# Where the second layer's remaining 24 gate products stand: all in the prompt attention, one or two per head

### What does this kernel compute?

```python
h = _rmsnorm(x, norm_mix[l])
qkv_a, z_a, a_a, b_a, qkv_b, u_c, gate_logits = _split_cols(h @ w_in[l])
o_a, ... = _deltanet(...)
o_b, wins_new = _dilated_branch(qkv_b, pos0, prompt, wins0)     # the windowed attention
o_c, pool_new = _pool_branch(u_c, ...)
gates = sigmoid(gate_logits).reshape(B, T, N_BRANCH, D_MODEL)
merged = gates[0] * (o_a @ wb_a) + gates[1] * (o_b @ wb_b) + gates[2] * (o_c @ wb_c)
x = x + merged @ w_out[l]
x = x + _peer(_rmsnorm(x, norm_ffn[l]), ...)                     # experts, most of the time
```

### What was edited?

For the second layer, unit `u` of the prompt attention now holds product `u + u//2` where `u` is even, and that one and the next where `u` is odd: 24 products in 16 units. The samples' attention then has none (`gates_left` is 0) and GpSimd's stores move along. The first layer has the same products at the same places as before.

```diff
@@ class GateRun
+    def under_prompt(self, u):
+
+        if self.per == 2:
+            return [2 * u, 2 * u + 1]
+        return [u + u // 2, u + u // 2 + 1][0:1 + u % 2]
+
+    def done_under_prompt(self):
+
+        return 1 + max(self.under_prompt(4 * SLOTS - 1))
@@ window_prompt, GpSimd
-            for i in range(len(units) - 1):
+            for i in range(gates.run.done_under_prompt() // gates.run.per - 1):
                 gates.store(pool, i)
@@ window_prompt, TensorE
                 if u:
-                    gates.project(pe, gates.run.per * u)
+                    gates.project(pe, gates.run.under_prompt(u)[0])
                 turn(u, 1)
-                if gates.run.per == 2:
-                    gates.project(pe, 2 * u + 1)
+                for v in gates.run.under_prompt(u)[1:]:
+                    gates.project(pe, v)
                 turn(u, 2)
@@ window_prompt, ScalarE
                         if u:
-                            gates.copy(act, gates.run.per * u)
+                            gates.copy(act, gates.run.under_prompt(u)[0])
                         if u + 1 < len(units):
                             exps(u + 1)
-                    elif q == 1 and gates.run.per == 2:
-                        gates.copy(act, 2 * u + 1)
+                    elif q == 1:
+                        for v in gates.run.under_prompt(u)[1:]:
+                            gates.copy(act, v)
@@ window_samples
-    first_gate = gates.run.per * 4 * SLOTS
+    first_gate = gates.run.done_under_prompt()
@@ window_samples, GpSimd
-            for i in range(4 * SLOTS - 1, GATE_UNITS - 1):
+            for i in range(first_gate // gates.run.per - 1, GATE_UNITS - 1):
                 gates.store(pool, i)
```

### What did one profiled run look like?

One profiled execution on the slowest core, in us unless ns is written; L12 is line 12 of the kernel. 1 busy time (PEld: TensorE's weight loads), 2 busy tenths in 40 slices (PEclk: granted clock), 3 DMA queues, 4 the chain that ended last, 5 costly groups with the idle time before them and its releaser, 6 DMA issues. The chain is left out here.

```text
span 5142.3 us, 49431 instructions
## 1 busy us (share of the span) xinstructions
PE 4519.4 (88%) x16888; PEld 2619.9 (51%) x16888; DVE 3045.3 (59%) x7331; ACT 1218.3 (24%) x3081; POOL 1575.5 (31%) x1418
## 2 busy tenths in 40 slices
PE   8899999999999777779999997999998987777777
PEld 6866677755444333334457856776544443222222
DVE  6523323247777799975556423322577778999655
ACT  2211211022222233331112212110222222333211
POOL 0412000024344444443311411000344444444343
PEclk9999999999999999999999999999999999999988
DMA  2223242249999999999952123431799999999998
GB/s 108 83 85 112 73 146 102 96 186 414 415 415 408 418 420 415 411 414 419 413 218 99 50 83 115 151 118 72 281 419 417 412 413 418 420 415 410 417 413 346
DMA packets 246812, 1444.85 MB, mean 281 GB/s; under 512 B 25888, under 2 KB 64544, under 8 KB 93280
## 3 DMA queue, kind: packets, MB, share of 16 engines
q0 software_dynamic: 176608, 1263.35, 60.2%
q1 hardware_dynamic: 68224, 177.12, 9.4%
q10 hardware_dynamic: 1728, 1.22, 0.1%
HBM read 1412.27 MB, written 49.44 MB: 284 GB/s over the span
## 5 line engine op out<-in xcount | busy, mean ns | idle before, releaser
L2983 PE MATMUL ps<-early,diag 128*128 128x512 f32 (+1 forms) x3816 | 1810.0, 622 | 381.3 <-ACT diag L2891 380.9
L2773 POOL DMA_INDIRECT early<-in_peer,ids x980 | 1103.0, 1125 | 1437.7 <-PE ps L2983 1334.8
L2815 DVE SCALAR_TENSOR_TENSOR early<-early,rows 128x1024 f32<-128x1024 f32 x980 | 1185.9, 1223 | 483.1 <-DMA early<-in_peer,ids 479.9
L2983 PEld LDWEIGHTS ps<-early,diag 128*128 128x128 f32 (+1 forms) x3816 | 704.4, 192 | 1415.7 <-issue 781.0
L2891 ACT ACTIVATE diag<-consts_sb,weight 128x128 f32<-128x128 f32 (+1 forms) x1120 | 384.4, 389 | 706.0 <-DVE weight L2827 692.1
L1316 PE MATMUL ps<-hT,gate_ring 128*128 128x288 f32 (+2 forms) x1536 | 400.7, 416 | 6.9 <-ACT gate_out L1328 3.4
L2880 ACT ACTIVATE gel<-dot 128x2 f32<-128x2 f32 x576 | 117.3, 204 | 1179.1 <-DVE early L2815 986.8
L1316 PEld LDWEIGHTS ps<-hT,gate_ring 128*128 128x128 f32 x1536 | 282.5, 194 | 117.6 <-issue 27.3
L2983 PE MATMUL ps<-late,diag 128*128 128x512 f32 (+1 forms) x520 | 257.2, 640 | 75.6 <-ACT diag L2891 75.5
L2913 PE MATMUL ps<-late 128*128 128x320 f32 (+2 forms) x1024 | 251.8, 399 | 0.0
L2913 PEld LDWEIGHTS ps<-late 128*128 128x128 f32 x1024 | 189.7, 190 | 74.3 <-issue 28.7
(11 more groups left out here) (392 smaller groups left out, 5622.1 us busy)
## 6 DMA issues: line engine op xcount, KB each, us to landing
gate_ring<-in_in_gate POOLq DMA_DIRECT2D x48, 512.0 KB, 4.3
slot<-in_w_branch SPq DMA_DIRECT2D x16, 1152.0 KB, 5.2
ring<-in_in_delta SPq DMA_DIRECT2D x8, 2048.0 KB, 8.7
late<-in_peer_query SPq DMA_DIRECT2D x32, 512.0 KB, 7.9
early<-in_peer,ids POOLq DMA_INDIRECT x980, 15.3
slot<-gate_rows SPq DMA_DIRECT2D x16, 864.0 KB, 7.1
slot<-in_in_pool SPq DMA_DIRECT2D x6, 2048.0 KB, 10.5
gate_ring<-in_in_gate SPq DMA_DIRECT2D x24, 512.0 KB, 10.5
```

Source lines behind the costliest of these rows:

```text
L2773: pool.indirect_dma_start(place(q), None, table_rows, bass.IndirectOffsetOnAxis(ap=ids[:, n, c:c + 1], axis=0)).then_inc(s.pair[PLACE[q]], 16)
L2815: nc.vector.scalar_tensor_tensor(out=up, in0=up, scalar=1.0, in1=rows[:, n, :], op0=ALU.mult, op1=ALU.mult, accum_out=dot[:, i % 2, k:k + ...
L2983: ins = nc.tensor.matmul(g.ps[0:r, 2 * (n % 2) + m, :], diag[:, (SUMMED[q] - 1) % DIAGS, 0:r], place(q)[:, D + m * 512:D + (m + 1) * 512], ...
```

### What were the times without the change?

| | before |
|---|---|
| median time | 5138.15 us |
| profiled execution: time / span | 5144.07 / 5142.3 us |
| TensorE busy | 4519.4 us, 88% |
| VectorE busy | 3045.3 us, 59% |
| ScalarE busy | 1218.3 us, 24% |
| mean granted TensorE clock | 0.968 |
| all gate products (line 1316) | 1536 matmuls, 400.7 us |
| prompt attention of layer 1 | about 3105 to 3237 us of the span |
| samples' attention of layer 1 | about 3237 to 3287 us |

### What was expected?

Both attention stages were taken as chains of TensorE alternating with VectorE and ScalarE, TensorE busiest. The terms 13 - 4 - 11 + 3 gave about +1 us, hence 5139 us, range 5128 to 5149.

### What happened to the run time?

About level: a run takes 0.17% more time than it did.

| | before | after |
|---|---|---|
| median time (20 runs each) | 5137.17 us | 5145.56 us |
| lowest to highest | 5125.86 to 5140.40 | 5139.48 to 5150.34 |
| profiled execution: time / span | 5144.07 / 5142.3 us | 5145.24 / 5143.4 us |
| prompt attention, layer 1 | 129.99 us | 139.63 us |
| samples' attention, layer 1 | 50.34 us | 46.74 us |

The ratio of the times is 1.0017, 95% interval 1.0011 to 1.0023: the change costs 5.7 to 11.8 us, about 8.4, which is within 0.2% and all the same clear of the noise. The first grew by 9.6 us and the second gave back only 3.6.

A forecast was written before the change was run, and what follows sets the result against it.

The forecast's parts named there:

- The four terms of the sum: Prompt attention 13 us longer, 4 back from its clock; samples' attention 11 shorter, 3 lost to its clock: about +1 us.
- The samples' attention gets shorter by about 11 us at full clock, half of the moved work coming back as waits.: Samples' attention: eight products, 22.5 us of TensorE, leave; about half returns as waits, so about 11 us shorter.
- a wait come back at each of eight places: Samples' attention: at each removed product a wait like 1.56 us, or a little less than one product, returns.
- That stage, then with gaps, may lose about 3 us to the clock.: Samples' attention: with gaps left by the moved products, it may lose about 3 us to TensorE's clock.
- strongest way to end slower: Samples' attention mostly at half clock, its 20 us of matmuls doubled, no prompt clock returned: 5151 us; over 0.2% slower 0.12.
- The prompt attention gets longer by about 13 us at full clock.: Prompt attention: second products in odd units, partly hidden in waits, add about 13 us.
- The two narrow odd units: Prompt attention: a second product has nothing to hide behind there and costs about 2.4 us in each.
- the four middle units: Prompt attention: the second product hides mostly, but later transposition and copy leave about 1.2 us net for each.
- Some 4 us of the prompt attention's clock loss comes back.: Prompt attention, clock granted at 0.92 on average: with fewer idle gaps some 4 us may come back.

### Why the prediction came near and where its sum went wrong

The forecast was 5139 us and no measurable change; the kernel took 5145.56 us against 5137.17, ratio 1.0017 (1.0011 to 1.0023). The time lies in the range of 5128 to 5149 and within 0.2%, but the change is a real loss of about 8 us, not of 1. The four terms of the sum (13 and 11 us for the moved work in its two places, 4 and 3 us for the clock in them) came out at about 14.5, 10.8, 2.5 and 7.2. All four missed in the same direction, by 1.5, 0.2, 1.5 and 4.2 us, so nothing cancelled: the result lies in the range because the range reached 10 us up.

The main cause: the change moves eight gate products (22.5 us of TensorE) from a stage where they cost about 11 us to one where they cost about 14.5, and it takes from the first stage, the samples' attention, the work that kept TensorE's clock up. Of the 8.4 us, 3.7 are the dearer place and 4.7 are the clock (7.2 us more lost in the samples' attention, some 2.5 regained in the prompt attention). The samples' attention became 3.6 us shorter (50.34 to 46.74), not 11, because its granted clock fell from 0.96 to 0.74 behind waits of 3.2 to 3.8 us for VectorE. With filler matmuls (results not used) in those waits and most of the second half of the cached values loaded early, the same stage took 40.73 us at a clock of 0.92; with the early load alone it took 47.26 at 0.71. Here and below, a clock loss is what groups of matmuls took beyond their durations at full clock, and a time at full clock is the measured time less that loss.

Point by point:

- "The samples' attention gets shorter by about 11 us at full clock, half of the moved work coming back as waits." The size is right. Without the time lost to the low clock it is 48.9 us before (50.34 less 1.4) and 38.1 after (46.74 less 8.6): 10.8 us. That 38.1 is worked out; the nearest run, with fillers and early load, measured 40.73, of which 2.9 us was still low clock. The 48.9 is from one trace: with fillers in the prompt attention of the kernel before, the samples' attention took 50.59 us with only about 0.5 of low clock, as TensorE waited there for gate weights and cached values, so the gain at full clock lies between 10.8 and about 12 us. The places are not those of the forecast, which had a wait come back at each of eight places. Three products had hidden nearly whole: ahead of the first scores and of the first transposition of each pair of units the waits grew from 0.81, 0.77 and 0.97 us to 3.18, 3.69 and 3.77. At the five other places 0 to 1.35 us of wait came back. That these also add up to half is luck.
- "That stage, then with gaps, may lose about 3 us to the clock." This is the step that went wrong, and no row stood behind its 3 us: the stage lost 7.2 us more than before (8.6 against 1.4). The forecast's own strongest way to end slower named it, with mostly half clock for the stage, and gave it too little weight. Its price there was not worked through either: doubling 20 us of matmuls adds 20 us, not the 11 that would just cancel the gain. Measured, the stage's matmuls are 21.3 us at full clock and about half of the stretch was at the lower level.
- Not seen at all: the load of the second half of the cached values is issued only behind the second values product, and the third values product, which needs it, can start no sooner than 11 to 12 us after that. A stage that is otherwise fast meets it. With fillers in the samples' attention and no early load the third values product waited 3.45 us for it and the stage stopped at 45.0 us. In the changed kernel that wait is 1.35 us; with the early load alone it was still 1.01 us, for ScalarE, and the stage was no shorter, so the load explains almost nothing of the measured outcome.
- "The prompt attention gets longer by about 13 us at full clock." Nearly right: 120.3 us before (129.99 less 9.7) and 134.8 after (139.63 less 4.9), 14.5 us. The two narrow odd units (three tiles of scores, nothing to hide a second product behind), forecast at 2.4 us each, cost 2.4: with 22 products in the prompt attention, the narrow units holding one each as before, the stage was 4.8 us shorter than in the changed kernel, clock losses apart. The miss lies mostly in the four middle units (six or eight tiles), which grew by 5.7 us together instead of 4.8. With all eight second products' matmuls left out and their copies, loads and stores kept, the stage took 126.2 us, so TensorE's time is the cost and not the traffic.
- "Some 4 us of the prompt attention's clock loss comes back." 4.8 in the two traces compared, but that is luck as much as cause. Four kernels with identical code in this stage (the changed one and those that differ from it only in the samples' attention) took 136.6, 139.6, 142.0 and 142.0 us, which is 1.7 to 7.2 us above the 134.8 at full clock and 5.3 on average. The kernel before has one trace, with 9.7; the kernel without the second products' matmuls, with the same TensorE work, stood 5.9 us above the 120.3 at full clock. Taking 7.8 as the mean of those two, some 2.5 us came back. That is an estimate from few traces.

With these terms the sum is 14.5 - 2.5 - 10.8 + 7.2, about 8.4 us, an estimate that agrees with the measured difference of the medians. How closely is luck: with 4.8 for the 2.5 it is 6.1, which also lies in the measured 5.7 to 11.8. The two traces alone show 6.0 us over both stages and only 1.1 in the span. The rest of the program took 4962.0 us in the trace before and 4957.0 in the one after, and between 4956.6 and 4961.9 in the four traces of the changed kernel and the kernels that differ from it only in the samples' attention, so this difference shows no effect of the change.

The Trainium skill, page "TensorE: Matmul & The Clock Gate", section "What's actually happening", says that the slow clock is the default state and that activity releases it. By that rule a stage whose matmuls thin out pays for its waits twice, and the trace agrees: the transposition behind a wait of 3.69 us took 1.33 us instead of 0.77.

### What carries over to other kernels?

Work that fills another engine's waits has a second use: it holds TensorE's clock, so price moved filler work at both places at full clock, and then ask what the clock does in the stage that it leaves. Read that from the transposition or product right behind each new wait; the low clock took back 7.2 us in a stage that should have gained 10.8. And before a chain is shortened, look up when its next transfer can start: here it started behind a values product, and once fillers had kept the clock up, TensorE waited 3.45 us for it, where it waited 1.01 us for ScalarE with most of the transfer moved ahead.

### What was not expected of the hardware?

- Filler matmuls whose results nobody reads made the kernel before no slower, and its stage faster. Seven groups of five 128x192 matmuls (1.9 us a group) in waits of 1.7 to 2.6 us raised the prompt attention's granted clock from 0.92 to 1.00 and took it from 130.0 to 120.8 us; the whole went to a ratio of 0.9991 (0.9981 to 1.0000), the limit of what can be resolved.
- In the prompt attention TensorE was busy for 73% of the time before and for 80% after, with no wait over 2.7 us, and still fell to the lower level now and then: a product then took up to 4.45 us instead of 2.77. Which product is hit differs between traces of the same code, which moves this one stage by over 5 us.
